# The token mixer in groups of blocks beside the expert gathers, with weights streamed per group

## The diff under test

The two phases become one program. The mixer runs by groups of blocks, `[0] [1] [2, 3] [4, 5] [6, 7, samples]`; only block 0 and the modulation go ahead of the gathers, and every other group's mixer and queries are laid out in slots (one slot is four gathers of each table) of the stages before the group's rows are gathered. Each group streams `w_in`, `w_out` and `w_query` again as nine tiles of 2 MB through two places; `w_query` no longer stays on the chip. The convolution becomes 31 matmuls per channel chunk against diagonal matrices that ScalarE makes, and the trailing mean becomes matmuls against a scaled `w_pool`, one per tap. The modulation matmuls are written in four 32-row quarters. h2 of a block goes through DRAM between its norm and its stage. The row rings have six buffers instead of eight, and one pair of PSUM banks takes the sums.

```diff
-NU = 8
-NV = 8
...
+NU = 6
+NV = 6
+RING = 5
...
+GROUPS = [[0], [1], [2, 3], [4, 5], [6, 7, SB]]
...
+SPAN = [(0, NCH - 1), (0, NCH - 1), (NCH - 1, 2 * NCH - 1), (2 * NCH - 1, 4 * NCH - 2), (4 * NCH - 1, 6 * NCH - 2)]
...
+TILES = [("ada", n) for n in range(4)] + [("in", 0, m) for m in range(3)] + [("ada", n) for n in range(4, 10)]
+TILES += [("out", 0, h) for h in range(2)] + [("q", 0, q) for q in range(PARTS)] + [("ada", 10), ("ada", 11)]
+FIRST = len(TILES)
+for g_ in range(1, NG):
+    TILES += [("in", g_, m) for m in range(3)] + [("out", g_, h) for h in range(2)] + [("q", g_, q) for q in range(PARTS)]
...
+def query_steps(todo):
+
+    out = [("q", *todo[0]), ("s", *todo[0]), ("gap", 1)]
+    for i, (part, b) in enumerate(todo):
+        more = todo[i + 1:i + 2]
+        out += [("top", part, b, 0)] + [("q", *x) for x in more] + [("top", part, b, 1), ("top", part, b, 2), ("top", part, b, 3)]
+        out += [("s", *x) for x in more] + [("top", part, b, 4), ("top", part, b, 5)]
...
+def mixer_steps(g):
...
+    for b in bs:
+        out += [("xn", b), ("gap", 2), ("x", b)]
+    out += [("gap", 2)] if SB in bs else []
+    out += [("in", g, m, c) for m in range(3) for c in range(G)]
+    out += [("conv", g, c, h) for c in range(G) for h in range(2)]
+    out += [("pool", g, c) for c in range(G)]
+    out += [("mean", g), ("gap", 2), ("var", g), ("gap", 1), ("silu", g), ("gap", 1)]
...
+            def h2_store(b):
+                sp.wait_ge(h2_ready, b + 1)
...
+                sp.dma_start(h2_dram[b], norm_tile(b)).then_inc(h2_stored[b % 2], 16)
...
+            def diagonals(g, c, q):
...
+                for j in range(4 * q, min(4 * q + 4, CK)):
+                    last = act.activation(diag_at(g, c, j), ident[:, :], ACT.Copy, scale=cw[:, j, c:c + 1])
...
+            def modulation(n):
+                w = tile("ada", n)
...
+                for k in range(KC):
+                    for j in range(4):
+                        last = pe.matmul(bank[j * S:(j + 1) * S, 0:P], ct[:, k, :], w[:, k, j * P:(j + 1) * P],
+                                         start=(k == 0), stop=(k == KC - 1))
...
+            def project(g, m, c):
+                w = tile("in", g, m)
+                n = all_cols(g)
...
+                for k in range(KC):
+                    last = pe.matmul(ps[PROJ[c]][:, 0:n], w[:, k, c * P:(c + 1) * P], h1t[:, k, 0:n], start=(k == 0), stop=(k == KC - 1))
...
+            def convolve(g, c, q0, q1):
+                np = prompt_cols(g)
...
+                for q in range(q0, q1):
+                    pe.wait_ge(diag_ready, batch_no(g, c, q) + 1)
+                    for j in range(4 * q, min(4 * q + 4, CK)):
+                        last = pe.matmul(ps[2 + c % 2][:, 0:np], diag_at(g, c, j), zc[:, c, j:j + np], start=(j == 0), stop=(j == CK - 1))
...
+            def pool_out(g, c):
+                np, w = prompt_cols(g), WIN[c]
...
+                taps = [(wpn[:, c, :], 0)] + [(wpw[:, c, :], i) for i in range(w)]
+                for n, (m, i) in enumerate(taps):
+                    last = pe.matmul(ps[4 + c % 2][:, 0:np], m, zp[:, c, PS - i:PS - i + np], start=(n == 0), stop=(n == w))
...
+            def tokens(b, c):
...
+                for j0 in (0, 2):
+                    for j in (j0, j0 + 1):
+                        n = b * P + 4 * c + j
+                        pe.wait_ge(v_in[n % NV], 16 * (n // NV + 1))
+                    for h in range(2):
+                        for j in (j0, j0 + 1):
+                            n = b * P + 4 * c + j
+                            last = pe.matmul(acc[h][j * S:(j + 1) * S, :], act_x[:, i % 2, j, a:a + S],
+                                             v_ring[:, n % NV, h * HALF:(h + 1) * HALF], start=(c == 0), stop=(c == n_rows - 1))
+                            if h:
+                                last.then_inc(v_free, 1)
```

More of the change, by code:

```diff
@@ L35 @@
 CH = 4
-NU = 8
-NV = 8
-CPH = K // CH
-SH1, SC1, GT1, SH2, SC2, GT2 = range(NMOD)
-REG = [(0, HALF), (HALF, HALF), (T, S)]
+NCH = P // CH
+NSG = S // 4
 PARTS = 4
@@ new lines, in rows, with query_no @@
+def rows(b):
+    return P if b < NB else S
+def query_no(part, b):
+    g = GROUP_OF[b]
+    return PARTS * sum(len(x) for x in GROUPS[:g]) + part * len(GROUPS[g]) + GROUPS[g].index(b)
+def query_steps(todo):
[4 more added lines that the diff above has]
+        out += [("s", *x) for x in more] + [("top", part, b, 4), ("top", part, b, 5)]
+        if i and todo[i - 1][0] == PARTS - 1:
+            out.append(("turn", todo[i - 1][1]))
+    return out + [("gap", 1), ("turn", todo[-1][1])]
@@ new lines, with lay_out, cost, spread @@
+COST = {"state": 4, "xn": 3, "x": 2, "mean": 2, "var": 2, "silu": 2, "out": 14, "norm": 4, "turn2": 3, "q": 2, "s": 0.5, "top": 2.4,
+        "turn": 0.5, "state_out": 2}
+COST_BLOCK = {"in": 1.9, "conv": 3.6, "pool": 1.9}
+def lay_out():
+    slots = [[] for _ in range((NB + 1) * NCH)]
+    def cost(i):
+        if i[0] in COST_BLOCK:
+            return COST_BLOCK[i[0]] * sum(rows(b) for b in GROUPS[i[1]]) / P
+        return COST.get(i[0], 0)
+    def spread(items, s0, s1):
+        left, gaps, at, last = sum(cost(i) for i in items), sum(i[1] for i in items if i[0] == "gap"), float(s0), s0
+        for i in items:
+            if i[0] == "gap":
+                gaps -= i[1]
+                at = max(at, last + i[1])
+                continue
+            if i[0] == "norm" and int(at) % NCH >= NCH - 8:
+                at = float(int(at) + NCH - int(at) % NCH)
+            last = int(at)
+            slots[last].append(i)
+            at += cost(i) * max(s1 - at - gaps, 0) / left
+            at = max(min(at, s1 - 0.01), last)
+            left -= cost(i)
+    spread([("top", part, 0, i) for part in range(1, PARTS) for i in range(PIECES)] + [("gap", 2), ("turn", 0)], 0, 17)
+    for g in range(1, NG):
+        mixer, queries = mixer_steps(g), query_steps([(part, b) for part in range(PARTS) for b in GROUPS[g]])
+        if g == NG - 1:
+            queries += [("gap", 2)] + [("state_out", s) for s in range(4)]
+        spread(mixer + [("gap", 1)] + queries, *SPAN[g])
+    return slots
@@ L49, in build @@
     x1_dram = nc.dram_tensor("x1_scratch", [NT, D], F32, kind="Internal").ap()
[L50 to L67, removed]
+    h2_dram = nc.dram_tensor("h2_scratch", [NB + 1, P, D], F32, kind="Internal").ap()
+    mod_dram = nc.dram_tensor("mod_scratch", [12, P, P], F32, kind="Internal").ap()
     with ExitStack() as ctx:
@@ L112, in mixer_phase @@
[L112 to L120, removed]
+        ps = [ctx.enter_context(nc.psum_tensor(f"bank{i}", [P, HALF], F32)) for i in range(8)]
@@ new lines, in build @@
+        S2, A2, GT2 = range(3)
+        gfin = sb("gfin", [P, D])
+        wring = sb("wring", [P, 2, KC, HALF])
+        hbuf = sb("hbuf", [P, 3 * D])
+        h1t = hbuf[:, 0:KC * MAXN].rearrange("p (k n) -> p k n", k=KC)
+        sq, rs = h1t[:, 0:G], h1t[:, G]
+        bout = hbuf[0:1, 2 * D:3 * D]
+        mixt = sb("mixt", [P, 2 * G, MAXN])
+        mflat = mixt[:, :, :].rearrange("p k n -> p (k n)")
+        h2t = [hbuf[:, i * D:(i + 1) * D].rearrange("p (k t) -> p k t", k=KC) for i in range(2)]
@@ new lines, in cols, with pair, prompt_cols, all_cols @@
+        def cols(b):
+            i = GROUPS[GROUP_OF[b]].index(b)
+            return i * P, rows(b)
+        def pair(b):
+            return PAIR[GROUPS[GROUP_OF[b]].index(b) % 2]
+        def prompt_cols(g):
+            return P * sum(1 for b in GROUPS[g] if b < NB)
+        def all_cols(g):
+            return sum(rows(b) for b in GROUPS[g])
+        def tile_used(i):
+            t = TILES[i]
+            if t[0] == "ada":
+                return mod_ps, t[1] + 1
+            if t[0] == "in":
+                return proj_ps, 3 * G * t[1] + G * (t[2] + 1)
+            b = GROUPS[t[1]][-1]
+            return (mix_ps, b + 1) if t[0] == "out" else (q_ps, query_no(t[2], b) + 1)
@@ new lines, in _ @@
+            for c, q in ahead[:6]:
+                diagonals(0, c, q)
+            act.wait_ge(modt_ready, 1)
+            x_columns(0)
+            made = 6
+            for m in (0, 2):
+                for c in range(G):
+                    projected(0, m, c)
+                    if batch_freed(0, *ahead[made]) == 0:
+                        diagonals(0, *ahead[made])
+                        made += 1
+            for c in range(G):
+                while made < len(ahead) and batch_freed(0, *ahead[made]) <= batch_no(0, c, NQ - 1) + 1:
+                    diagonals(0, *ahead[made])
+                    made += 1
+                convolved(0, c)
@@ new lines, in add_x @@
+            def add_x(b):
+                n = rows(b)
+                x = xr_at("x1", b)[0:n]
+                dve.wait_ge(mix_ps, b + 1)
+                dve.wait_ge(gt1_in, 16 if b < NB else 16 * (1 + NS))
+                xr_wait(dve, "x1", b)
+                for h in range(2):
```

(180 more changed lines are left out.)

1556 lines of the change are left out of this document (829 added, 727 removed).

## The program it belongs to

```python
sh1, sc1, gt1, sh2, sc2, gt2 = split(silu(c) @ w_ada + b_ada, 6)
h1 = rmsnorm(x, g_norm1) * (1 + sc1) + sh1
proj = h1 @ w_in + b_in                                   # 1024 -> hp 512, cv 512, cg 512
d = [wsum(hp_g, w) / cnt - hp_g for g, w in enumerate((2, 4, 8, 16))]   # trailing means, 4 groups of 128
pool_out = d_g @ w_pool[g] * pool_scale
glu = cv * sigmoid(cg)
conv = depthwise_causal_conv(glu, width=31) + conv_b
conv_out = silu(layernorm(conv))
x = x + gt1 * (concat(pool_out, conv_out) @ w_out + b_out)
h2 = rmsnorm(x, g_norm2) * (1 + sc2) + sh2
q = h2 @ w_query                                          # 1024 -> 8 heads x 2 x 128
s = q . sub_keys; top 16 of each half; top 16 of the 256 sums -> eid, gate
a = gelu(u_table[eid] . h2) * gate
x = x + gt2 * sum(a * v_table[eid])
y = rmsnorm(x, g_final)
```

## The kernel as it stood

| what | value |
|---|---|
| time, median of three | 3967.93 us |
| the profiled execution: time, span | 3968.97 us, 3967.1 us |
| busy: TensorE, VectorE, GpSimd, ScalarE | 2386.1, 2304.5, 2326.0, 195.6 us |
| bytes moved by DMA | 1186.76 MB, mean 299 GB/s |
| of these by the gathers (software queue) | 1107.43 MB, 74.9% of the DMA engines' span |
| of these by the other queue | 77.64 MB, 5.4% |
| first `u` gather issued, first `v` gather issued | 629.39 us, 950.6 us |

### One profiled run, no edit

One profiled execution on the slowest core, in us unless ns is written; L12 is line 12 of the kernel. 1 busy time (PEld: TensorE's weight loads), 2 busy tenths in 40 slices (PEclk: granted clock), 3 DMA queues, 4 the chain that ended last, 5 costly groups with the idle time before them and its releaser, 6 DMA issues.

```text
span 3967.1 us, 26476 instructions
## 1 busy us (share of the span) xinstructions
PE 2386.1 (60%) x8237; PEld 983.8 (25%) x8237; DVE 2304.5 (58%) x5029; ACT 195.6 (5%) x313; POOL 2326.0 (59%) x2258
## 2 busy tenths in 40 slices
PE   8894973212665555556655565566656555655597
PEld 2352333210222222222212221222122312231122
DVE  2499217897557566646665665566547566646401
ACT  1000100000000000000000000000000000000000
POOL 0022003446777767777776676777776677657765
PEclk9997986555777787777887777788778778768799
DMA  7301324667999989999999898999999999989998
GB/s 266 132 1 60 119 73 154 223 204 277 331 370 338 383 314 342 347 377 338 350 367 342 335 346 331 356 370 348 364 351 351 336 341 375 347 313 343 375 366 312
DMA packets 333721, 1186.76 MB, mean 299 GB/s; under 512 B 35709, under 2 KB 36373, under 8 KB 333554
## 3 DMA queue, kind: packets, MB, share of 16 engines
q0 software_dynamic: 304128, 1107.43, 74.9%
q1 hardware_dynamic: 29451, 77.64, 5.4%
HBM read 1175.83 MB, written 9.70 MB: 299 GB/s over the span
## 4 chain that ended last, share of the span: by engine, by line
POOL 26%; another core or an unknown queue 18%; issue 14%; PE 10%; DVE 8%; DMA 8%; ACT 1%; DVEq 1%; SPq 0%; POOLq 0%; ACTq 0%
POOL v_ring L721 13%; POOL u_ring L711 13%; PE bank L1018 7%; DMA v_ring<-in_v_table_dram,eidt 5%; DVE u_ring L901 4%; PE bank L987 2%; DMA u_ring<-in_u_table_dram,eid 2%; PE bank L994 1%; DVE work L823 1%; DVEq L829 0%; ACT qt L754 0%; DVE work L845 0%; DVE work L842 0%; DVE keyno L847 0%
## 5 line engine op out<-in xcount | busy, mean ns | idle before, releaser
L1018 PE MATMUL bank<-v_ring,act_x 128*32 128x512 f32 x4224 | 1498.9, 787 | 889.6 <-DMA v_ring<-in_v_table_dram,eidt 757.5
L901 DVE CUSTOM_DVE_ANT_0 u_ring<-u_ring,h 128x1024 f32<-128x1024 f32 x1056 | 1267.2, 1225 | 553.3 <-DMA u_ring<-in_u_table_dram,eid 395.1
L721 POOL DMA_INDIRECT v_ring<-in_v_table_dram,eidt x1056 | 1157.0, 1096 | 607.4 <-issue 261.4
L711 POOL DMA_INDIRECT u_ring<-in_u_table_dram,eid x1024 | 1070.2, 1045 | 495.9 <-issue 302.5
L1018 PEld LDWEIGHTS bank<-v_ring,act_x 128*32 128x32 f32 x4224 | 413.9, 134 | 1942.7 <-DMA v_ring<-in_v_table_dram,eidt 1064.7
L987 PE MATMUL bank<-h2t,wq 128*128 128x128 f32 x2304 | 331.9, 302 | 140.9 <-issue 118.0
L987 PEld LDWEIGHTS bank<-h2t,wq 128*128 128x128 f32 x2304 | 309.1, 214 | 176.0 <-issue 152.8
L247 POOL TENSOR_TENSOR wq<-wq 128x1038 f32<-128x1038 f32 (+3 forms) x10 | 25.3, 2526 | 287.2 <-ACTq L303 286.4
L484 PE MATMUL bank<-h1t,wbuf 128*128 128x512 f32 (+1 forms) x576 | 188.2, 490 | 8.5 <-DVEq L379 7.3
L994 PE MATMUL bank<-keyt,qt 128*128 128x128 f32 x288 | 57.4, 360 | 219.5 <-ACT qt L754 113.3
L400 DVE SCALAR_TENSOR_TENSOR mixt<-wq,cw,mixt 128x1024 f32<-128x1024 f32 x120 | 162.8, 1357 | 9.3 <-issue 0.4
(11 more groups left out here) (157 smaller groups left out, 1361.8 us busy)
## 6 DMA issues: line engine op xcount, KB each, us to landing
wbuf<-in_w_ada_dram SPq DMA_DIRECT2D x12, 2048.0 KB
v_ring<-in_v_table_dram,eidt POOLq DMA_INDIRECT x1056
u_ring<-in_u_table_dram,eid POOLq DMA_INDIRECT x1024
xr<-in_x_prompt_dram SPq DMA_DIRECT2D x16, 512.0 KB, 3.3
wq<-in_w_query_dram SPq DMA_DIRECT2D x4, 2048.0 KB, 16.1
wbuf<-in_w_in_dram SPq DMA_DIRECT2D x2, 2304.0 KB, 8.3
wbuf<-in_w_out_dram SPq DMA_DIRECT2D x1, 4096.0 KB, 12.8
x_scratch<-xr SPq DMA_DIRECT2D x8, 512.0 KB, 2.6
```

What stands on the lines that cost most here:

```text
L711: pool.indirect_dma_start(u_ring[:, n % NU], None, u_rows, bass.IndirectOffsetOnAxis(ap=col, axis=0)).then_inc(u_in[n % NU], 16)
L721: pool.indirect_dma_start(v_ring[:, n % NV], None, v_rows, bass.IndirectOffsetOnAxis(ap=eidt[:, b % 3, t:t + 1], axis=0)).then_inc(v_in[n ...
L901: dve.tensor_tensor_reduce(u_ring[:, n % NU], u_ring[:, n % NU], h2[:, b % 2], 1.0, 0.0, ALU.mult, ALU.add, dot[:, b % 2, k:k + 1]).then_i ...
L1018: last = pe.matmul(acc[b % 2][i][j * S:(j + 1) * S, :], act_x[:, j, r * S:(r + 1) * S], v_ring[:, n % NV, i * HALF:(i + 1) * HALF], start= ...
```

## Timing with the edit

Run time went up by 1.7%.

The kernel with the change takes 4043.9 us (median of ten runs, 4024.21 to 4051.71) against 3969.23 us before: 1.0173 of the time, with a 95% interval of 1.0141 to 1.0205. It is slower by about 70 us. The profiled execution spans 4055.0 us, 88 us more than that of before.

A forecast was written before the change was run, and what follows sets the result against it. It took the opening without gathers, then landed rows with DMA at 0.93, to bound the kernel, engines having slack: 3968 - 390 + 170 + 25 + 15 = 3788 us, predicted as 3785 us, range 3640 to 3900 us.

The forecast's parts named there:

- sum of five terms: Whole kernel: 3968 us before, minus 390 opening, plus 170 weight and h2 bytes, 25 first gather stage, 15 rings and accumulators.
- The opening: Before the first gather: mixer of all blocks but the first leaves, first gather near 240 us rather than 629, 390 us removed.
- The extra bytes: Gather stages: weights read four more times and h2 through memory, some 80 MB; 60 MB unabsorbed at 348 GB/s, about 170 us.
- The step that failed: Gathers from 960 us on: TensorE and VectorE mostly wait for rows and have slack, 1167 and 1217 us busy of 2000.
- The rival: Gather stages: interleaved mixer stalls in-order engines handing work over; 50 us lost in each of five, about 4040 us; slower 0.10.
- The first gather stage: First stage of gathers: VectorE already busy 288 of 332 us, so mixer work there adds about 25 us.
- Rings of six and one accumulator pair: Row rings and accumulators: six rows rather than eight and one accumulator pair add about 15 us.

## Looking back

### Why the prediction was wrong

The prediction was 3785 us, from a sum of five terms; measured were 4043.9 us, slower than before by a ratio of 1.0173. The main cause is crowding: the mixer and the searches of two or three blocks were packed into parts of two stages. There a slot (four gathers of each table) lasts 20 to 26 us on the mean, against 11.3 us where nothing lies beside the gathers, and DMA is busy only 0.62 to 0.76. With the searches of five blocks (2, 3, 6, 7 and the samples) and about three quarters of the mixer's matmuls of the same blocks left out, the kernel took 3767.39 us, 0.948 of the time before, against 1.0173 with all of it: about 275 us.

- **The opening: right.** The prediction had the first gather move from 629 to about 240 us and called all of it won. It is issued at 200 us (199.97 against 629.39), and the opening is 422 us shorter; the first 212 us ran at 259 GB/s, where 176 had been taken.
- **The extra bytes: near in size, but not what decided.** The prediction put 60 MB at 348 GB/s, some 170 us, onto the gather stages. With both crowdings thinned, stages 1 to 5 were 209 us longer than before at the same 0.93 of DMA; they moved 67 MB more, which at that rate would be 192 us, an estimate. Yet with seven eighths of those weight loads left out and the crowding kept, the ratio moved only from 1.0173 to 1.0107, some 26 us, and the two long stages from 573 and 573 to 560 and 561 us. So while the stages are crowded most of the price of the bytes is hidden.
- **The step that failed: slack read as an average.** The prediction said that TensorE and VectorE "both have slack: 1167 and 1217 us busy" of 2000, and so its sum charged nothing for the mixer's and the searches' time beside the gathers after the first stage. The runs put that time at 288 us (stages 1 to 5 take 2432 us, and 2144 with both thinned). The slack was there over the stage: in stage 1 TensorE was busy 363 and VectorE 322 of 573 us. But the layout does not spread over it: first come the mixer's matmuls, then the searches. In stage 1 six slots hold most of the mixer of two blocks (TensorE busy 130 of 154 us, VectorE 32), and eleven hold both searches (VectorE busy 196 of 227 us). In VectorE's timeline four rows, a piece of a search and the next four rows follow one another, so rows wait behind the work that is listed ahead of them, their places in the rings of six stay taken, and GpSimd waits: in stage 1 124 us for TensorE to free places and 91 us for VectorE, in stage 5 152 us for VectorE. A slot cannot be shorter than the work of its busiest engine, and a stage is the sum of its slots; averages over the stage bound it from below only. The Trainium skill, Perfetto Trace Analysis, Optimization Strategy, says that where the most-contended engine changes over time, interleaving those regimes may improve performance. Here the opening fell by 422 us, and still the kernel took 1.0173 of the time before.
- **Which engine: both, in different slots.** With the searches of the five blocks left out the ratio fell to 0.9733 (some 175 us), with three quarters of the mixer's matmuls left out to 0.9911 (some 105 us), with both to 0.948. Moving the searches of the last group over 30 slots, with nothing left out, took stage 5 from 573 to 430 us and, as the mixer then had fewer slots, stage 4 from 448 to 536 us; some 30 us of either move are the hand-over told below, which went from stage 5 to stage 4.
- **The rival: named, but its price came near by luck.** The prediction's other side was that the mixer beside the gathers stalls engines that work in order, as they hand work to each other: 50 us in each of five stages, 4040 us, at a chance of one in ten. The 50 us came from no row. The loss in those stages came to 288 us, but 240 us of it in two stages, and it went with the amount of work in a slot: the larger part left with VectorE's searches, which the rival did not name. The one long hand-over that the traces show is told below; it lies outside the 288 us.
- **Smaller terms.** The first gather stage grew by 45 us where 25 were expected. Rings of six and one accumulator pair were put at 15 us, with no row behind it, and no run changes them alone; stages 6 and 7 run with them, with nothing beside, and are 67 us shorter than before together. The last stretch is 35 us longer; why was not tried.

The sum as measured, in the profiled executions: -422 opening, +45 stage 0, +209 stages 1 to 5 with the crowding thinned, +288 crowding, -67 stages 6 and 7, +35 rest, which is the +88 us between the spans. The split of stages 1 to 5 goes by a run that leaves work out, so it is an attribution. That the same work can be laid out without either crowding, and at no price elsewhere, was not shown: with one block per group, nothing left out, the first of these stages were back at 0.92 to 0.96 of DMA, but the weights were read three more times and the kernel took 1.0245 of the time before.

One hand-over inside the 573 us of stage 5 is neither crowding: VectorE waits 39.05 us for the samples' rows to be read back from DRAM. SyncE issues 64 small loads of modulation rows one after another, 42.07 us in all, between VectorE's last work on these rows and their store and read-back; GpSimd then waits 34.12 us for a place that VectorE frees (timelines of SyncE, VectorE and GpSimd in the kernel after, idle time in brackets). The wait stays in the run with both crowdings thinned (40.3 us of VectorE), so it lies in the 209 us and not in the 288. A run with these loads elsewhere was not made.

```profile
2536.90 42.07 SPq L433 DMA_DIRECT2D mod<-mod_scratch  x64
...
2585.38 1.23 DVE L1019 CUSTOM_DVE_ANT_0 scratch<-xr 128x1024 f32<-128x1024 f32 x1 [39.05 <-DMA xr<-x_scratch]
...
2591.53 1.68 POOL L647 DMA_INDIRECT u_ring<-in_u_table_dram,eid  x1 [34.12 <-DVE dot L1128]
```

### What to carry to other kernels

When work moves beside a stream, ask of every slot what its busiest engine needs, not of the stage what each engine needs on average: VectorE was busy 52% of the whole span and still set the length of 27 slots. The layout to try is the bursts of different engines in the same slots, and each engine's own work spread evenly; no run here shows such a layout winning (one block per group took 1.0245 of the time before, the searches over more slots 1.0111). Bytes and crowding need not add: leaving out 66 MB while the stages were crowded saved some 26 us, and with the crowding thinned 67 MB more would by their rate be 192 us. Price each with the other taken away.

### What the runs showed that was not expected

- A gather stage with no search or mixer beside it runs at 373 and 369 GB/s with DMA at 0.98, in 363 and 368 us, where the stages before the change took 380 to 401 us at 0.91 to 0.95. So 0.93 was not the gathers' limit. The difference, 12 to 38 us in a stage, is what the evenly spread queries and search of the kernel before may have cost; that is inferred, as the two kernels differ in their rings and banks too.
- TensorE's granted clock in the six slots that its mixer matmuls fill is 0.96, and 0.69 in stage 6, where it mostly waits for rows. The crowding on TensorE is amount of work and not a low clock.
